# The layer loop of a two-layer transformer kernel, unrolled in the program or run as a loop on each engine

## The diff under test

On each of the five engines the loop over the layers becomes a loop that the engine runs: the program holds the body once, `l` is a register, and the engine jumps back to the start of the body after the first layer. Every count and every address that contains `l` is then worked out from that register as the program runs.

```diff
         def _(sp):
             passes = sp.alloc_register("sp_passes")
             sp.reg_mov(passes, 0)
-            for l in range(DEPTH):
+            with sp.Fori(0, DEPTH) as l:
                 rounds = sp.snap(l * ROUNDS + sp.snap(passes, min_val=0, max_val=8) * PASS_ROUNDS)
...
             pool.reg_mov(passes, 0)
-            for l in range(DEPTH):
+            with pool.Fori(0, DEPTH) as l:
                 pool.wait_ge(params_free, l + 1)
...
             pe.reg_mov(passes, 0)
-            for l in range(DEPTH):
+            with pe.Fori(0, DEPTH) as l:
                 before_l = pe.snap(passes, min_val=0, max_val=8)
                 rounds = pe.snap(l * ROUNDS + before_l * PASS_ROUNDS)
...
             act.reg_mov(passes, 0)
-            for l in range(DEPTH):
+            with act.Fori(0, DEPTH) as l:
                 before_l = act.snap(passes, min_val=0, max_val=8)
...
             dve.reg_mov(passes, 0)
-            for l in range(DEPTH):
+            with dve.Fori(0, DEPTH) as l:
                 before_l = dve.snap(passes, min_val=0, max_val=8)
                 step = Chain(vector_step, l * VECTOR_STEPS)
```

## What the kernel has to compute

```python
for l in range(DEPTH):
    mod_ctx = (silu(c_ctx) @ w_mod[l] + b_mod[l])[None, None, :]
    mod_lat = (silu(c) @ w_mod[l] + b_mod[l])[:, None, :]
    y_p, ctx_p = layer(y_p, mod_ctx, P, l)
    for i in range(6):
        states[i].append(ctx_p[i])
    y_s, _ = layer(y_s, mod_lat, P, l, cached)      # cached: the six caches of layer l

def layer(x, mod, P, l, ctx=None):
    sh1, sc1, g1, sh2, sc2, g2 = split(mod, 6)
    h = rms_norm(x, P["norm_attn_pre"][l]) * (1 + sc1) + sh1
    a, new_ctx = token_mix(h, P, l, ctx)            # three attention branches, gates, w_out
    x = x + g1 * rms_norm(a, P["norm_attn_post"][l])
    h = rms_norm(x, P["norm_ffn_pre"][l]) * (1 + sc2) + sh2
    return x + g2 * rms_norm(moe(h, P, l), P["norm_ffn_post"][l]), new_ctx
```

## Where the time went without the edit

| what | before |
|---|---|
| median of 3 runs (lowest, highest) | 1780.98 us (1780.18, 1781.18) |
| the profiled execution: its own time, its span | 1780.98 us, 1779.2 us |
| instructions in the span | 21835 |
| TensorE matmul, busy | 1687.9 us (95%) |
| VectorE, ScalarE, GpSimd busy | 438.5, 321.5, 116.8 us |
| moved by DMA | 559.83 MB, mean 315 GB/s |
| instruction queues q8 and q14 | 66 packets of 1.08 MB in all, 29 of 0.23 MB |
| mean granted TensorE clock | 0.979 |

### One profiled run, no edit

The page is one execution under the profiler, slowest core; times in us unless marked ns, Lnnn a source line. Parts: engine busy times, 40 slices in busy tenths (PEclk is TensorE's granted clock), DMA queues, the critical chain, the costliest instruction groups (busy, mean ns, idle before and its releaser), DMA issues.

```text
span 1779.2 us, 21835 instructions
## 1 busy us (share of the span) xinstructions
PE 1687.9 (95%) x8063; PEld 905.8 (51%) x8063; DVE 438.5 (25%) x1240; ACT 321.5 (18%) x754; POOL 116.8 (7%) x157
## 2 busy tenths in 40 slices
PE   4999998979999999999989999999699999999995
PEld 3877787533333333433368878774233333334432
DVE  2125444341111111111131444434211111111112
ACT  1010341111111111111110113302111111111111
POOL 3001000010000000001010000000100000000000
PEclk9999998989999999999999999899899999999998
DMA  9994223348999999999999632234699999999992
GB/s 356 419 380 144 95 95 113 155 154 357 420 420 419 419 420 420 419 419 417 418 391 403 228 116 106 71 136 157 229 415 420 419 419 419 420 420 420 419 417 101
DMA packets 87727, 559.83 MB, mean 315 GB/s; under 512 B 15917, under 2 KB 16065, under 8 KB 23121
## 3 DMA queue, kind: packets, MB, share of 16 engines
q1 hardware_dynamic: 72576, 528.51, 72.9%
q0 software_dynamic: 15056, 30.00, 4.9%
HBM read 575.95 MB, written 4.78 MB: 326 GB/s over the span
## 4 chain that ended last, share of the span: by engine, by line
PE 90%; DMA 5%; DVE 3%; issue 1%; ACT 1%; SPq 0%; DVEq 0%; POOL 0%; POOLq 0%; PEldq 0%; ACTq 0%
PE PS L974 25%; PE PS L580 13%; PE PS L997 12%; PE PS L1019 11%; PE PS L485 6%; PE PS L818 5%; PE PS L866 3%; DMA ring<-in_blocks 3%; PE PS L531 2%; PE PS L598 2%; PE PS L645 2%; PE PS L904 2%; DMA ring<-in_expert_blocks 2%; PE PS L804 1%; PE PS L708 1%
## 5 line engine op out<-in xcount | busy, mean ns | idle before, releaser
L974 PE MATMUL PS<-ring,region 128*64 128x512 f32 x2048 | 463.5, 598 | 2.2 <-ACT region L1239 1.7
L974 PEld LDWEIGHTS PS<-ring,region 128*64 128x64 f32 x2048 | 155.8, 138 | 298.4 <-issue 289.3
L580 PE MATMUL PS<-region,ring 128*128 128x256 f32 x1088 | 245.2, 381 | 0.0
L1019 PE MATMUL PS<-region 128*128 128x512 f32 x512 | 241.0, 594 | 0.0
L997 PE MATMUL PS<-ring,region 128*64 128x512 f32 x1024 | 233.8, 598 | 0.2
L580 PEld LDWEIGHTS PS<-region,ring 128*128 128x128 f32 x1088 | 203.8, 190 | 33.5 <-issue 6.3
L1655 DVE SCALAR_TENSOR_TENSOR region<-region,PS 128x256 f32<-128x256 f32 x64 | 26.9, 421 | 698.1 <-ACT region L1246 698.1
L485 PEld LDWEIGHTS PS<-const,region 128*128 128x128 f32 (+1 forms) x925 | 108.0, 143 | 133.5 <-issue 68.1
L485 PE MATMUL PS<-const,region 128*128 128x128 f32 (+1 forms) x925 | 140.7, 282 | 36.4 <-DMA region<-in_c 11.9
L997 PEld LDWEIGHTS PS<-ring,region 128*64 128x64 f32 x1024 | 67.8, 136 | 157.3 <-issue 156.7
L1250 ACT ACTIVATE region<-PS 128x512 f32<-128x512 f32 x128 | 76.4, 597 | 265.7 <-PE PS L997 265.7
(11 more groups left out here) (243 smaller groups left out, 997.2 us busy)
## 6 DMA issues: line engine op xcount, KB each, us to landing
ring<-in_expert_blocks SPq DMA_DIRECT2D x384, 1024.0 KB, 18.0
ring<-in_blocks SPq DMA_DIRECT2D x120, 1024.0 KB, 17.7
region<-post_rows POOLq DMA_DIRECT2D x8, 512.0 KB, 4.8
h_table<-region POOLq DMA_DIRECT2D x4, 544.0 KB, 7.2
region<-in_w_kvk POOLq DMA_DIRECT2D x2, 640.0 KB, 13.6
region<-in_mla_w_ukv POOLq DMA_DIRECT2D x2, 512.0 KB, 17.4
region<-in_post_pack POOLq DMA_DIRECT2D x2, 512.0 KB, 20.6
region<-h_table,region POOLq DMA_INDIRECT x64, 8.3
```

The lines of the kernel that those rows point to most:

```text
L580: last = pe.matmul(PS[:, j % 2, m * T:(m + 1) * T], w[:, k, m * P:(m + 1) * P], hT[:, k, :], start=(k == 0), stop=(k == KC - 1))
L974: last = pe.matmul(PS[e * CAP:(e + 1) * CAP, 0, :], xe[:, k, e * CAP:(e + 1) * CAP], w[:, k % 4, :], start=(k == 0), stop=(k == KC - 1), s ...
L1019: last = pe.matmul(PS[:, 4 + 2 * t + half, :], hot[:, t * P:(t + 1) * P], og[:, half * HALF:(half + 1) * HALF], start=False, stop=True, sk ...
```

## A guess before measuring

Bounds: weight traffic and TensorE in the expert stages; block arrival and a VectorE chain at the turn. Little arithmetic cost plus 0 to 3 us showing from VectorE's jump gave about +2 us, 1783 us, range 1778 to 1793.

## Measured

Slower: a run takes 0.55% more time than it did.

| | before | after |
|---|---|---|
| median of 5 runs (lowest, highest) | 1780.18 us (1778.04, 1781.18) | 1789.97 us (1788.63, 1791.96) |
| ratio, with 95% interval | | 1.0055 (1.0042 to 1.0068) |
| profiled execution: span | 1779.2 us | 1791.0 us |

The changed kernel is slower by 9.8 us, 0.55%. The prediction had 1783 us as the likeliest time and gave "within 0.2%" the largest chance, 0.48; the measured time falls under "slower", which had 0.37, and lies in its range of 1778 to 1793 us. The profiled execution of the changed kernel took 1792.57 us, 2.6 us above its median; the one of the kernel before took 1780.98 us.

The account below looks back on a forecast made before the run.

Parts of the forecast that it names:

- within 0.2%: Outcome class for the whole kernel's time, within 0.2% of the time before; given the largest chance, 0.48.
- slower: Outcome class for the whole kernel's time, slower than before; chance 0.37, against 0.15 for faster.
- VectorE's jump: At the turn between the layers: the jump back has no row of its own and was taken as 1.5 to 4 us.
- The register arithmetic: In front of waits and addresses that held the layer as a constant: should cost little; comparable gaps are both 0.04 us.
- TensorE's jump: At about 890 us, at the turn: hidden by TensorE's 6.09 us of waiting for blocks.
- those of SyncE and GpSimd: Jumps of these two engines: made with work queued ahead; no size given.
- the tight engine: VectorE at the turn: first new-layer instruction at 899.45, second normalised tile by about 905.5, TensorE's second batch through at 905.76.
- Some 1.5 us of VectorE's delay: At the turn: of a late VectorE some 1.5 us are hidden and 0 to 3 us show.
- The sum of +2 us: Whole kernel: little arithmetic cost plus what shows of VectorE's delay, about +2 us, giving 1783 us.
- The strongest way to a slower time: Arithmetic not fitting beside VectorE's 0.19 us steps: 0.06 us on some 100 steps per layer, 12 us, 1793 us.

## Afterwards

### Why the prediction was right in its range and wrong in its likeliest case

**The main cause.** The loss comes from VectorE's jump back to the head of the layer loop. VectorE stands still for 5.21 us before its first instruction of layer two, and in the profiled execution for another 2.21 us before an instruction some 8 us later. Its chain (normalise the output of layer one, scale it, modulate it) is what TensorE waits for at the turn, so the first projection starts 7.03 us later, counted from the last expert matmuls, and TensorE, idle meanwhile, begins it on a lowered clock (0.86 granted on average against 1.00), which takes 16.25 us in place of 14.05. Together that is 9.2 of the 11.8 us between the two profiled spans; by the medians the whole change is 9.8 us. With VectorE alone unrolled the kernel took 1780.93 us against 1780.48 us before; with VectorE alone looped, 1789.30 us; with VectorE's jump moved into a stretch where it waits 6.29 us for ScalarE anyway, and all five engines looped, 1781.38 us.

**What the stop is.** At the turn (the 50 us from 880 us) the instruction queue q14 moved 1 packet in the kernel before and 7 in the changed one. From the view of the DMA queues, first before, then after (packets, MB, share of 16 engines):

```profile
q14 instruction: 1, 0.01, 0.0%
```

```profile
q14 instruction: 7, 0.06, 0.3%
```

So code is loaded at the jump that is not loaded there without it: with registers but no jump it was again 1 packet, with VectorE alone looped 5, and with all engines but VectorE looped 3. (Over the whole span this does not tell the two apart: of the growth from 29 to 42 packets, registers without a jump already bring 8.) That the engine stands still because its code has to come first is inferred from this, not shown by a run that changed the loading alone. The Trainium skill (Runtime: NRT & Kernel Launch, Instruction fetch mechanics) states it so: "A taken branch whose target isn't in the current 2-page window forces a DMA fetch of the target page before execution can continue — an ifetch stall." The traces agree with that rule: TensorE stops at its jump as well (3.88 us), and so does VectorE in each trace where it jumps on the critical chain (5.21 us twice). The Trainium skill (Advanced Engine Details and Errata, Control Flow Timing) gives about 51 ns for an unconditional branch and about 108 ns for a comparing one. As an estimate from that page, a jump would cost about 0.1 us; the 5.21 us measured here are for a jump back over a whole layer's code, and the measurement decides.

**Point by point.**

- The register arithmetic would cost little, since the expert pass already waits on expressions of that form with the same 0.04 us gap. Right: the unrolled kernel with the layer number in a register on all engines took 1780.76 us, ratio 1.0009 (0.9999 to 1.0018), and VectorE's short steps stayed at 0.19 us. Not quite nothing: the end of layer one became 0.46 us longer on VectorE, which without the jump is hidden in a wait of 0.53 us.
- TensorE's jump would be hidden by its 6.09 us wait for blocks, and those of SyncE and GpSimd by queued work. Right: TensorE stopped for 3.88 us, its wait for blocks shrank to 1.44 us, and with only VectorE unrolled no loss was left.
- VectorE would be the tight engine. Right, and it is the whole of it.
- VectorE's jump would take 1.5 to 4 us, from the 1.53 us at the entry into the pass loop. This is the step that failed: the jump was mis-sized, from a row of another kind, the entry into a loop and not a jump back over a layer. It took 5.21 us, and 2.21 us more came later in one of two traces.
- Some 1.5 us of VectorE's delay would stay hidden. Too much: about 0.9 us did. In the kernel before, VectorE waited for TensorE 0.53 us ahead of the copy of the parameters and 0.62 us behind it; in the changed kernel both waits are gone. Counted from the last expert matmuls, the copy comes 7.44 us later and the first projection 7.03 us, so 0.53 + 0.41 us were hidden.
- The sum of +2 us left out what the idle time does to TensorE's clock: 2.2 us on the projection behind it.
- The strongest way to a slower time was given as arithmetic that does not fit beside VectorE's steps, 1793 us. The time came near it, but the cause was another one: steps kept their length.
- The range held in part by luck. By the prediction's own terms, a jump of 1.5 to 4 us with 1.5 us hidden shows as 0 to 2.5 us (it said 0 to 3), so the jump alone reached 1783.5 us; the range went up to 1793 us only through the arithmetic, which did not come about.

### What to carry to other kernels

A loop that the engines run had two prices here: its arithmetic, which cost nothing clear of noise (1780.76 us with the registers alone, ratio 1.0009), and its jump back over a layer's code, which stopped VectorE, ScalarE and TensorE for 3.9 to 5.2 us. Whether a short body has such a stop was not tried. Look for each engine at what it does in the gap of the jump: if it waits there for another engine or for data, as TensorE did for blocks, the jump is free; if it carries the critical chain, the stop is paid nearly in full, and again in TensorE's clock. Such a loop can be turned so that the jump falls where that engine already waits; here that gave back 8.6 of 9.8 us (1789.97 to 1781.38 us) with the loops on all five engines kept.

### What was not expected of the hardware

The stop after a jump back differs by engine: 5.21 us on VectorE in two kernels, 3.86 to 3.94 us on TensorE in three; on ScalarE the idle time ahead of its first instruction of layer two was 4.21 and 4.23 us in the two traces in which "issue" ended it. A second stop can follow some instructions later (2.21 us on VectorE), and it was absent in another trace with the same loop on VectorE. Why VectorE stops longer than TensorE, and whether the weight traffic that fills the DMA engines at that moment (a share of 1.00 over the 50 us of the turn) lengthens it, stays open: it was not tried.
